# Causal mask of attention: matrix products into PSUM replaced by VectorE additions

### Which function is being tuned?

```python
mask = kpos[None, :] <= qpos[:, None]
# differential heads: two maps on the halves of q and k
a1 = softmax(where(mask, q1 @ k1.T, -inf)); a2 = softmax(where(mask, q2 @ k2.T, -inf))
o = (a1 - lam * a2) @ v
# forgetting heads
sc = scale * q @ k.T + c[:, None] - c[None, :]
o = softmax(where(mask, sc, -inf)) @ v
```

### Which lines change?

TensorE no longer runs the mask product: the last score product of a row closes the accumulation and raises `scores_ready`. VectorE's `negmax` gets an addition ahead of the maximum: the row's last 128 columns in PSUM plus the mask, in place, with a wait on a semaphore of its own (`masked`) before the maximum reads. The mask gets a buffer of its own in float32; the two ScalarE copies go; VectorE waits once for the built mask.

```diff
@@ scores (TensorE)
-                            nc.tensor.matmul(out, q_rest[mp][:, qs], k_both, start=False, stop=False,
-                                             skip_group_check=True)
+                            last = nc.tensor.matmul(out, q_rest[mp][:, qs], k_both, start=False, stop=True,
+                                                    skip_group_check=True)
                         else:
                             product(out, q_hi[:, qs], q_lo[:, qs], k_hi[:, c0:c1], k_lo[:, c0:c1], True, False)
-                            nc.tensor.matmul(out, negones_r[:], cm[:, c0:c1], start=False,
-                                             stop=False, skip_group_check=True)
-                    nc.tensor.matmul(s_ps[:, bank_pair, i * P:keys], ident_r[:], mask_r[:], start=False,
-                                     stop=True, skip_group_check=True).then_inc(scores_ready, 1)
+                            last = nc.tensor.matmul(out, negones_r[:], cm[:, c0:c1], start=False,
+                                                    stop=True, skip_group_check=True)
+                    last.then_inc(scores_ready, 1)
@@ ScalarE, start
-            A(ident_r[:], ident[:], ACT.Copy)
-            A(mask_r[:], mask_f, ACT.Copy)
@@ negmax (VectorE)
                     dve.wait_ge(scores_ready, task(hd, i, mp, diff).at(1))
                     c = NEG + 2 * (i % 2) + mp
+                    diagonal = s_ps[:, mp if diff else i % 2, i * P:n]
+                    V.tensor_tensor(diagonal, diagonal, mask_f[:], ALU.add).then_inc(masked, 1)
+                    dve.wait_ge(masked, task(hd, i, mp, diff).at(1))
                     V.tensor_reduce(colc[:, c:c + 1], s_ps[:, mp if diff else i % 2, 0:n], AX, ALU.max,
                                     negate=True).then_inc(negmax_ready, 1)
@@ VectorE, ahead of the heads
+            dve.wait_ge(gp_const, 1)
             for hd in range(DIFF_HEADS):
```

More of the change, by code:

```diff
@@ L383, in build_trunk @@
         ident = sb("ident", [P, P])
-        ident_r = sb("ident_r", [P, P], F32R)
-        mask_f = zt[:, 0, 0:P]
         q_twice, q_rest, k_pair = (q_hi, q_lo), (q1_rest, q2_rest), (k_hi, k_lo)
-        mask_r = sb("mask_r", [P, P], F32R)
+        mask_f = sb("mask_f", [P, P])
         negones_r = sb("negones_r", [P, P], F32R)
@@ L439, in build_trunk @@
         vt_ready, v_hi_ready, v_lo_ready = sem("vt_ready"), sem("v_hi_ready"), sem("v_lo_ready")
+        masked = sem("masked")
         scores_ready, negmax_ready, exp_ready, w_ready = (sem("scores_ready"), sem("negmax_ready"),
@@ L1179, in _ @@
                                                    pattern=[[-1, DIFF_HEADS]], channel_multiplier=1))
-            steps.link(nc.gpsimd.memset(mask_f, 0.0))
-            nc.gpsimd.affine_select(out=mask_f, in_=mask_f, compare_op=ALU.is_ge, fill=MASKED,
+            steps.link(nc.gpsimd.memset(mask_f[:], 0.0))
+            nc.gpsimd.affine_select(out=mask_f[:], in_=mask_f[:], compare_op=ALU.is_ge, fill=MASKED,
                                     base=0, pattern=[[-1, P]], channel_multiplier=1).then_inc(gp_const, 1)
```

### What does the profiler show before the change?

How to read it: one execution, slowest core, us unless ns; L and a number is a source line. 1 busy time by engine, 2 the same in 40 slices (tenths; PEclk the granted TensorE clock), 3 DMA queues, 4 the chain that set the end, 5 groups by cost and what they waited for, 6 DMA issues and landing times.

```text
span 2573.1 us, 32385 instructions
## 1 busy us (share of the span) xinstructions
PE 2513.9 (98%) x11896; PEld 2074.8 (81%) x11896; DVE 1859.5 (72%) x2582; ACT 1157.0 (45%) x1880; POOL 760.5 (30%) x566
## 2 busy tenths in 40 slices
PE   7999999899999999999999999999999999999998
PEld 6888888787888778888778888888788886888887
DVE  7677655657666799998665668585766669999876
ACT  6556433535443444444642334254544444444364
POOL 2000000024332256665420000002422325666542
PEclk9999999999999999999999999999999999999999
DMA  3100100122333433232221011112233333332222
GB/s 134 29 30 25 33 25 25 48 84 100 110 103 119 128 123 105 99 127 70 82 98 42 25 33 33 33 42 90 95 107 114 111 130 116 110 120 99 82 66 82
DMA packets 78639, 207.63 MB, mean 81 GB/s; under 512 B 8672, under 2 KB 10736, under 8 KB 78496
## 3 DMA queue, kind: packets, MB, share of 16 engines
q1 hardware_dynamic: 75552, 195.85, 23.0%
q0 software_dynamic: 2224, 7.54, 0.8%
q10 hardware_dynamic: 720, 2.36, 0.2%
HBM read 163.25 MB, written 42.47 MB: 80 GB/s over the span
## 4 chain that ended last, share of the span: by engine, by line
PE 78%; DVE 14%; ACT 3%; issue 3%; DMA 1%; POOL 1%; DVEq 0%; POOLq 0%; SPq 0%; ACTq 0%
PE gemm_ps L765 12%; PE gemm_ps L767 11%; PE gemm_ps L766 11%; PE s_ps L765 8%; PE s_ps L766 8%; PE s_ps L767 8%; PE to_ps L766 5%; PE to_ps L767 5%; PE to_ps L765 5%; PE s_ps L962 1%; DVE wlo L2400 1%; DVE wlo L1978 1%; DVE b_blocks_lo L2497 1%; PE to_ps L872 1%; DVE a_blocks L2497 1%
## 5 line engine op out<-in xcount | busy, mean ns | idle before, releaser
L765 PE MATMUL gemm_ps<-a_hi,whi 128*128 128x512 f32 x1024 | 422.9, 413 | 17.7 <-DVE a_lo L1987 10.7
L767 PE MATMUL gemm_ps<-a_hi,wlo 128*128 128x512 f32 x1024 | 402.0, 393 | 0.0
L766 PE MATMUL gemm_ps<-a_lo,whi 128*128 128x512 f32 x1024 | 400.7, 391 | 0.0
L765 PEld LDWEIGHTS gemm_ps<-a_hi,whi 128*128 128x128 f32 x1024 | 193.8, 189 | 58.0 <-issue 19.1
L767 PEld LDWEIGHTS gemm_ps<-a_hi,wlo 128*128 128x128 f32 x1024 | 192.9, 188 | 42.8
L766 PEld LDWEIGHTS gemm_ps<-a_lo,whi 128*128 128x128 f32 x1024 | 194.0, 189 | 33.0 <-issue 1.4
L2400 DVE TENSOR_TENSOR wlo<-wraw,whi 128x512 fp32r<-128x512 f32 (+1 forms) x204 | 182.0, 893 | 32.6 <-ACT whi L1645 32.2
L1645 ACT ACTIVATE whi<-wraw_a 128x512 fp32r<-128x512 f32 (+1 forms) x204 | 122.6, 602 | 181.4 <-PE s_ps L767 139.4
L2400 DVE TENSOR_TENSOR wlo<-wraw_a,whi 128x512 fp32r<-128x512 f32 (+1 forms) x204 | 176.1, 864 | 32.1 <-ACT whi L1645 31.0
L1273 POOL TENSOR_TENSOR hid_raw<-hid_raw 128x512 f32<-128x512 f32 x104 | 173.5, 1679 | 77.6 <-DVE a_blocks L2497 24.8
L765 PE MATMUL s_ps<-b_blocks_hi,whi 128*128 128x512 f32 x448 | 177.8, 397 | 7.2 <-DVE wlo L2400 6.6
(11 more groups left out here) (398 smaller groups left out, 6374.0 us busy)
## 6 DMA issues: line engine op xcount, KB each, us to landing
wraw<-panels SPq DMA_DIRECT2D x90, 512.0 KB, 3.6
wraw<-folds SPq DMA_DIRECT2D x60, 512.0 KB, 4.4
wraw_a<-folds SPq DMA_DIRECT2D x60, 512.0 KB, 4.3
hid_raw<-hidden SPq DMA_DIRECT2D x120, 256.0 KB, 3.7
hidden<-sumsq SPq DMA_DIRECT2D x64, 256.0 KB, 2.5
hidden<-zs SPq DMA_DIRECT2D x32, 256.0 KB, 2.1
hidden<-zt SPq DMA_DIRECT2D x32, 256.0 KB, 2.0
h<-x_t SPq DMA_DIRECT2D x11, 512.0 KB, 5.5
```

What stands on the lines that cost most here:

```text
L765: nc.tensor.matmul(out, hi_w, hi_x, start=start, stop=False, skip_group_check=True)
L766: nc.tensor.matmul(out, hi_w, lo_x, start=False, stop=False, skip_group_check=True)
L767: return nc.tensor.matmul(out, lo_w, hi_x, start=False, stop=stop, skip_group_check=True)
```

### What were the times without the change?

| | us |
|---|---|
| three runs | 2572.22, 2576.57, 2576.54 |
| median | 2576.54 |
| span of the profiled execution | 2573.1 |
| TensorE busy | 2513.9 |
| VectorE busy | 1859.5 |
| ScalarE busy | 1157.0 |

### Did it help?

Run time stayed within half a per cent, up by 0.44%.

| | before | after |
|---|---|---|
| median, us | 2575.6 (2572.2 to 2576.6, 4 runs) | 2586.4 (2586.0 to 2587.4, 4 runs) |
| span of the profiled execution, us | 2573.1 | 2585.0 |
| ratio | | 1.0044, 95% interval 1.0032 to 1.0056 |

The kernel became slower by 10.8 us. The prediction was 2587.0, +10.5 on its own base, and slower.

What follows compares the result with a forecast made beforehand. It took VectorE's chain to bound rows 0 to 4 of differential heads, despite TensorE's 98%. Differential heads +11.0, heads 4 to 6 -1.5 and head 7 +1.0 gave +10.5 us on the 2576.5 median: 2587.0 us, range 2577 to 2596.

Steps and rivals of the forecast that it cites:

- The step, 0.29 + 0.03: Ahead of each row's maximum on VectorE: addition plus wait lengthen a row by 0.32 us, bounds 0.20 and 0.45.
- The wait's price: VectorE waiting on its own addition: the maximum starts 0.03 us after its end; without the wait the step would be 0.20.
- Where the step lands in a differential head: Heads 0 to 3: additions on VectorE's chain in rows 0 to 4 count; 2.9 us a head, 2.3 in head 0.
- The waits of TensorE: Differential heads, before the transposes of rows 0 to 3: TensorE idles for VectorE's weights, some 5 us a head.
- TensorE's 98%: Rival, whole kernel: TensorE is the bound, additions are covered and 96 products gained, -9.6 us, 2567; chance 0.12.
- Heads 4 to 6: Forgetting heads with half the VectorE work: removed products earn, -0.7, -0.4 and -0.4, together -1.5 us.
- the price of a product: TensorE's stream: each removed mask product is worth 0.10 us, 9.6 for all 96 if TensorE were the bound throughout.
- The addition of row 0: Heads 4 to 6, ahead of ScalarE's exponential: taken as nothing in head 4 and 0.2 us in heads 5 and 6.
- Head 7: Last head, running on VectorE: additions in four rows, 4 x 0.32 less about 0.3 for products, cost 1.0 us.
- the sum: Whole kernel: 11.0 - 1.5 + 1.0 = +10.5 us, giving 2587.0 us on the median.
- The clock: TensorE in differential heads: new pauses each below 2 us, so no fall expected, clock at 1.00 in heads 1 to 3.
- the prediction's rival: Differential heads: TensorE's clock falls after pauses, up to 1.7 us a head, +10.5 + 6.8, 2594; chance 0.08.

Runs made afterwards that it cites:

- e4_no_wait: Against the changed kernel: additions write an SBUF buffer beside the scores, which stay unmasked, and the maximum does not wait for them; 2581.1 us, ratio 1.0020 to before.
- e1_diff_only: Against the kernel before: VectorE adds the mask in heads 0 to 3 only, heads 4 to 7 keep the mask product; 2587.3 us, ratio 1.0047.
- e6_off_chain: Against the kernel before: VectorE adds the mask only in rows 6 and 7 of heads 0 to 3 and rows 1 to 7 of heads 4 to 6; 2572.9 us.

### Why was the prediction right?

*The step, 0.29 + 0.03.* Measured 0.291 and 0.32. The row of the same shape with its result in SBUF was the right neighbour: PSUM in place costs 0.291, SBUF 0.284. The wait's price was right as well, and it is half of the loss: with it +10.8 and +11.4, without it +5.3. The Trainium skill, VectorE: DVE Perf Modes, section "The DRAIN you can't avoid", says of chained copies that the semaphore "costs nothing extra here", and adds that a next instruction that is not held starts earlier. The trace disagrees with the first and agrees with the second: 0.32 with the wait against 0.20 without it, for the same two instructions. If the wait had cost nothing, the change would have cost +5.3.

*Where the step lands in a differential head.* Start of each row's first transposes in head 2, counted from the head's value transposes, against before:

| us | row 0 | 1 | 2 | 3 | 4 | 5 | 6 | next head |
|---|---|---|---|---|---|---|---|---|
| predicted | +0.77 | 1.41 | 2.05 | 2.69 | 3.01 | 3.11 | | 2.9 |
| after, step 0.32 | +0.84 | 1.33 | 2.16 | 2.83 | 3.16 | 3.32 | 3.14 | 3.04 |
| e4_no_wait, step 0.20 | +0.45 | 0.67 | 1.24 | 1.64 | 1.85 | 1.87 | 1.69 | 1.60 |

Two additions a row in rows 1 to 3, one at row 4, next to nothing at row 5, a little given back from row 6 on: each in the place that the prediction took from VectorE's order, and each row's share within 0.2. The waits of TensorE were put at 1.2, 0.7, 1.1 and 1.5 us for rows 0 to 3, which the prediction rounds to some 5 us a head (they add up to 4.5). They are 1.04, 0.57, 0.55 and 1.40, 3.56 together, with 0.70 more in rows 4 and 5; row 2's is half of its figure. Head 0: +2.06 for 2.3. Four heads: +11.2 for 11.0.

*TensorE's 98%.* The page's share of busy time spoke for a gain, up to 9.6 us by the length of the products. The Trainium skill, Perfetto Trace Analysis, section "Identifying the Most-Contended Engine", would have the engine of highest occupancy optimized first, TensorE judged by its weight loads, which is TensorE here (81% against 72%). The runs show no gain from moving all 96: without any mask there were 4.4 us to win, and the added VectorE time outweighed them.

*Heads 4 to 6.* -2.12 for -1.5. The direction and the reason were right; the term was mis-sized. I had counted seven products of 0.10 in head 4, and six less 0.2 in the others. With no mask at all the heads are shorter by 0.85, 0.86 and 0.74, and the first two are 8 x 0.107: the price of a product was right, and in heads 4 and 5 all eight earn; head 6's saving is that of seven. The addition of row 0 costs nothing in head 4 and 0.2 in heads 5 and 6, as taken: row 0's transposes stand 3.80 us from the head's start in head 4 and 4.00 in the two others, where all three stood at 3.80 or 3.81 before.

*Head 7* can't be told. Row 7's second group of transposes stands 1.12 us later in the head than before (39.06 against 37.94), and the prediction had 1.0. But e1_diff_only and e6_off_chain have before's instructions in head 7, and there it stands at 36.79 and 38.37: the same instructions spread over 1.6 us, so the nearness is luck. Against e6_off_chain, whose clock fell at nearly the same places of the head as after's, the difference is 0.69.

*What the sum did not have.* In the profiled executions heads 0 to 6 take 9.1 us more, head 0 begins 0.5 sooner, and so head 7 starts 8.60 later (473.91 against 465.31). From there to the end it is another +3.3; the prediction had 1.0 there, all of it in head 7. But before's profiled execution stood 3.4 below its median, which the prediction had noted. From head 7's start to the end before took 2107.8 us (2573.1 - 465.31), e1_diff_only 2109.6 (2585.6 - 476.00) and e6_off_chain 2111.3 (2571.9 - 460.62), all with the same instructions there; after took 2111.1. So single executions differ by more than the +3.3 behind head 7's start, and I read nothing into it, except for one thing that can be seen, which stands in the last section. What the experiments bear out is the part up to head 7: 11.2 in the differential heads for 11.0, and -2.1 for -1.5 in heads 4 to 6. That the whole came out at +10.8 for +10.5 owes something to luck: these two terms erred in opposite directions, and head 7's can't be told.

*The clock* stayed at 1.00 in heads 1 to 3 of the kernel after, with pauses up to 1.40, as predicted.

### What carries over to other kernels?

A busy share of 98% does not say that an engine's instructions are worth their length: here 9.6 us of products were worth 4.4, and only in the stretches where nothing else ended last. Before moving work from a full engine to a half-empty one, take the one moment at which the full engine hands over, and see by how much the other's result is early: where it is only 0.06, what is put ahead of it counts nearly whole (three additions of 0.32 moved row 0's transposes by 0.84), and a wait of the engine on itself counts as well (0.12 here). The same change may earn in one kind of stage and cost in another, so cost it by stage and, where it pays, make it there alone (-2.6 us here).

### What was not expected?

The granted clock around head 7. Before had one stretch at 0.50 there; after has three, each of 3.3 us:

```profile
479.20:482.50 3.30, 3.30 (x7) 1.74 (x6) 2.54 (x8) 2.44 (x7) 0.00 (x0) 0.50 0.00 0
499.70:503.00 3.30, 3.30 (x12) 2.79 (x11) 3.21 (x6) 2.00 (x5) 0.00 (x0) 0.50 0.00 0
520.20:523.50 3.30, 3.05 (x8) 2.46 (x8) 2.42 (x4) 2.50 (x5) 0.91 (x2) 0.50 0.97 355
```

They follow pauses of TensorE of 3.15, 2.34 and 1.97 us. It looks as if longer pauses did it, but before has the third pause as well (1.98 us, ending at 508.86) and no fall there. And e1_diff_only has in head 7 the instructions of before, and two of its pauses are of the same length to the hundredth, 2.76 (row 0) and 1.78. Its timeline and the stretches behind these pauses:

```profile
480.38 0.33 PE L883 MATMUL to_ps<-ident,prob 128*128 128x128 f32 x1 [2.76 <-DVE prob L2104]
...
497.75 0.44 PE L774 MATMUL s_ps<-k_hi,q_hi 128*128 128x384 f32 x1 [1.78 <-DVE pt_lo L2150]
```

```profile
480.30:484.30 4.00, 3.92 (x17) 2.72 (x18) 3.24 (x11) 3.23 (x9) 0.00 (x0) 1.00 0.01 4
...
499.00:503.00 4.00, 4.00 (x15) 3.28 (x14) 3.52 (x6) 2.33 (x5) 0.00 (x0) 0.57 0.00 0
```

Before, the clock fell behind the pause of 2.76 and not behind that of 1.78, as its timeline and stretch show:

```profile
488.76 0.45 PE L765 MATMUL s_ps<-k_hi,q_hi 128*128 128x384 f32 x1 [1.78 <-DVE pt_lo L2134]
```

```profile
488.70:492.70 4.00, 3.94 (x21) 3.22 (x21) 2.84 (x6) 1.75 (x5) 0.00 (x0) 1.00 0.00 0
```

In e1_diff_only it is the other way round. In e6_off_chain, with the same instructions again, the clock was at 0.50 around both of these pauses (2.76 and 1.81). So the length of one pause does not settle whether the clock falls behind it, and the bound of 2 us that the prediction's rival went by, read from one pause, was too simple; what decides stays open.
